# A two-layer hybrid step: w_in and the tables issued behind the first group's h, pooling means as own steps, one buffer for both norms, weight rings of four

**Profiler page.** How to read it: one execution, slowest core, us unless ns; L and a number is a source line. 1 busy time by engine, 2 the same in 40 slices (tenths; PEclk the granted TensorE clock), 3 DMA queues, 4 the chain that set the end, 5 groups by cost and what they waited for, 6 DMA issues and landing times.

```text
span 2756.0 us, 49659 instructions; the slowest of 8 cores (2743.8 to 2756.0 us)
## 1 busy us (share of the span) xinstructions
PE 2599.8 (94%) x14684; PEld 1289.9 (47%) x14684; DVE 1434.4 (52%) x3366; ACT 1399.7 (51%) x3338; POOL 751.8 (27%) x921
## 2 busy tenths in 40 slices
PE   3589999999999999998999999999999999999897
PEld 1245444444444445544555454444444444445554
DVE  2555454546464545553454646473746556464632
ACT  2445544545554545554455565564646455554543
POOL 4223223232312212322212231423223231323321
PEclk9699999999999999999999999999999999999999
DMA  7257997867575758576745344344444345354654
GB/s 144 37 108 123 200 205 165 222 165 192 156 189 148 198 160 213 158 190 167 223 159 172 127 131 153 123 154 127 151 123 145 131 123 161 115 166 135 180 173 163
DMA packets 158304, 432.37 MB, mean 157 GB/s; under 512 B 25760, under 2 KB 57632, under 8 KB 157216
## 3 DMA queue, kind: packets, MB, share of 16 engines
q1 hardware_dynamic: 132080, 358.07, 40.9%
q0 software_dynamic: 24672, 70.53, 17.2%
q10 hardware_dynamic: 1296, 0.63, 0.1%
HBM read 446.33 MB, written 78.77 MB: 191 GB/s over the span
## 4 chain that ended last, share of the span: by engine, by line
PE 80%; DVE 6%; DMA 4%; issue 4%; POOL 3%; ACT 1%; DVEq 0%; SPq 0%; POOLq 0%; ACTq 0%
PE ps_all L810 29%; PE ps_all L796 28%; PE ps_all L936 8%; PE ps_all L840 6%; PE ps_all L828 4%; PE ps_all L897 2%; POOL s_acc L1485 2%; DMA s_wdn<-w_dn 2%; PE ps_all L884 1%; PE ps_all L913 1%; DVE s_stat L1359 1%; DVE s_P L1236 1%; DMA s_wdn<-dn_bf 1%; DVE s_h L1389 1%; DMA s_h<-xT 1%
## 5 line engine op out<-in xcount | busy, mean ns | idle before, releaser
L796 PE MATMUL ps_all<-s_xm,s_wup 128*128 128x512 bf16 (+2 forms) x4608 | 1016.9, 363 | 23.3 <-DMA s_wup<-w_up 9.1
L810 PE MATMUL ps_all<-s_aT,s_wdn 128*128 128x512 bf16 (+2 forms) x4608 | 1012.7, 363 | 20.6 <-DVE s_h L1389 15.5
L1389 DVE TENSOR_TENSOR s_h<-s_h,ps_all 128x512 f32<-128x512 f32 (+2 forms) x720 | 461.2, 644 | 874.1 <-PE ps_all L810 705.8
L1148 ACT ACTIVATE ps_all<-ps_all 128x512 f32<-128x512 f32 (+2 forms) x576 | 317.9, 552 | 718.4 <-PE ps_all L796 717.6
L796 PEld LDWEIGHTS ps_all<-s_xm,s_wup 128*128 128x128 bf16 x4608 | 443.4, 98 | 479.2 <-issue 51.6
L810 PEld LDWEIGHTS ps_all<-s_aT,s_wdn 128*128 128x128 bf16 x4608 | 441.9, 98 | 482.2 <-issue 54.6
L1485 POOL TENSOR_TENSOR s_acc<-s_acc,s_sq 128x512 f32<-128x512 f32 (+2 forms) x270 | 319.0, 1182 | 275.8 <-ACT s_sq L1070 259.0
L1152 ACT ACTIVATE s_aT<-ps_all 128x512 bf16<-128x512 f32 (+2 forms) x576 | 324.6, 564 | 54.5 <-ACT ps_all L1148 2.2
L1070 ACT ACTIVATE s_sq<-s_h 128x512 f32<-128x512 f32 (+2 forms) x360 | 210.4, 594 | 227.8 <-DVE s_h L1389 133.5
L1127 ACT ACTIVATE s_P<-ps_all,s_stat 128x256 bf16<-128x256 f32 x520 | 240.4, 482 | 28.3 <-DVE s_stat L1366 28.1
L1485 POOL TENSOR_TENSOR s_acc<-s_sq 128x512 f32<-128x512 f32 (+2 forms) x45 | 53.1, 1179 | 688.5 <-ACT s_sq L1070 688.5
(11 more groups left out here) (122 smaller groups left out, 1740.2 us busy)
## 6 DMA issues: line engine op xcount, KB each, us to landing
s_wup<-up_bf SPq DMA_DIRECT2D x248, 512.0 KB, 4.0
s_wdn<-dn_bf SPq DMA_DIRECT2D x248, 512.0 KB, 4.6
s_wup<-w_up POOLq DMA_DIRECT2D x40, 512.0 KB, 10.9
s_wdn<-w_dn POOLq DMA_DIRECT2D x40, 512.0 KB, 11.5
s_h<-xT SPq DMA_DIRECT2D x40, 256.0 KB, 7.4
h_mid<-s_h SPq DMA_DIRECT2D x40, 256.0 KB, 9.6
s_h<-h_mid SPq DMA_DIRECT2D x40, 256.0 KB, 4.5
yT<-s_h SPq DMA_DIRECT2D x20, 512.0 KB, 3.1
```

Source lines behind the costliest of these rows:

```text
L796: r = pe.matmul(ps_t[u.bank][:, 0:g.n - g.c0], lhsT=wup_t[p % 3][:, k, (i % 2) * 128:(i % 2) * 128 + 128], rhs=x[:, k, g.c0:g.n], start=(k ...
L810: r = pe.matmul(ps_t[u.bank][:, 0:g.n - g.c0], lhsT=wdn_t[p % 3][:, fc, (c % 2) * 128:(c % 2) * 128 + 128], rhs=aT_t[S // 8 % 2][:, fc, 0: ...
L1148: act.activation(out=x, in_=x, func=AF.Relu).then_inc(A_RL, 1)
L1389: dve.tensor_tensor(out=h, in0=h, in1=ps_t[u.bank][:, 0:g.n - g.c0], op=ALU.add).then_inc(FREE[u.bank], 1)
```

**Starting point.**

| what | before |
| --- | --- |
| time, median of 3 runs | 2759.97 us |
| lowest and highest | 2759.32, 2779.82 us |
| profiled execution: time, its span | 2757.79 us, 2756.0 us |
| TensorE, VectorE, ScalarE, GpSimd busy | 94%, 52%, 51%, 27% |

**Computes.**

```python
def _project(h, g, w):
    xn = _rmsnorm(h, g)
    p = jnp.einsum('btd,de->bte', xn, w)        # columns: q | k | v | pool input u
...
def _pool_mix(u_all, pos_all, n_out, pool_w, pool_scale):
...
    for g, w in enumerate(POOL_WINDOWS):        # (2, 4, 8, 16), 128 columns each
...
        wsum = cs0[:, t_idx + 1, lo_c:hi_c] - cs0[:, lo, lo_c:hi_c]
        cnt = jnp.minimum(pos_all[t_idx] + 1, w).astype(jnp.float32)
        d = wsum / cnt[None, :, None] - uf[:, t_idx, lo_c:hi_c]
        outs.append(jnp.einsum('btc,ce->bte', d, pool_w[g].astype(jnp.float32)))
    out = jnp.concatenate(outs, axis=-1) * pool_scale.astype(jnp.float32)
    return out.astype(u_all.dtype)

def _mlp(h, g, w_up, w_down):
    xn = _rmsnorm(h, g)
    a = jax.nn.relu(jnp.einsum('btd,df->btf', xn, w_up))
    return jnp.einsum('btf,fd->btd', a * a, w_down)

def reference(...):                             # two layers; the sample rows do the same with a cache
...
        q, k, v, u = _project(hp, ln1[l], w_in[l])
        q = _rope(q, pos_p)
        k = _rope(k, pos_p)
        a = _prompt_attention(q, k, v, attn_sinks[l])     # window of 128, learned sinks
        pm = _pool_mix(u, pos_p, L, pool_w[l], pool_scale[l])
        hp = hp + jnp.einsum('bte,ed->btd', jnp.concatenate([a, pm], axis=-1), w_out[l])
        hp = hp + _mlp(hp, ln2[l], w_up[l], w_down[l])
...
    y_prompt = _rmsnorm(hp, ln_f)[:, N_META:]
```

**Modification.**

1. The three loads of w_in leave GpSimd's start and are issued after its second, third and fifth addition of the first group's squares; six tables (rope, masks, sinks, scales, counts) leave ScalarE's start and are issued after its last square of the first group.
2. VectorE's part of `w` and `ws` becomes the steps `me` and `ms`, with places of their own in the list, so other VectorE work can stand between the window sums and the mean. The next `u` waits for `me` as it waited for `w`.
3. The buffer of the first norm's rows (`xa`) goes. The two buffers of the second norm, by the parity of the group, hold the rows of both norms. The first norm of a group now waits for the last `up` of the group two before it, in place of all projections of the group before it; the second norm waits for the group's own projections.
4. The room goes to the weight rings: four pieces each in place of three. The planner's assumed landing of the first `u` goes from 33 to 40 us.

Left out of the diff: the same replacement of 3 by WR and of the buffers' names in the other places.

```diff
@@ -22,6 +22,7 @@
 WINS = (2, 4, 8, 16)
 NTOK = 16 + 2 * SEQ + 128
 NH = 3
+WR = 4
 NP = 16
 
 GROUPS = [
@@ -134,7 +135,7 @@
         self.clock = {"pe": 0.0, "act": 0.0, "dve": 0.0, "pool": 0.0}
         self.use, self.end, self.steps = {}, {}, []
         first = self.groups[0]
-        self.landing = {("sq", first, 1, 0): 12.0, ("qkv", first.tiles[0]): 25.0, ("u", first, 0): 33.0, ("fd", 0, 0): 82.0,
+        self.landing = {("sq", first, 1, 0): 12.0, ("qkv", first.tiles[0]): 25.0, ("u", first, 0): 40.0, ("fd", 0, 0): 82.0,
                         ("sq", self.groups[1], 1, 0): 54.0}
         self.nw = {}
         self.order()
...
-                    "w": [("pool", 0.5 + (0.2 + 0.0021 * n) * (1 + (st[2] if k == "w" else 0))), ("dve", 0.25 + n * 0.0021)],
-                    "ws": [("pool", 1.2 * (1 + (st[2] if k == "ws" else 0))), ("dve", 0.4)],
+                    "w": [("pool", 0.5 + (0.2 + 0.0021 * n) * (1 + st[2]))], "me": [("dve", 0.25 + n * 0.0012)],
+                    "ws": [("pool", 0.3 + 0.8 * (1 + st[2]))], "ms": [("dve", 0.4)],
                     "op": [("pe", n * 0.00338 + 0.02), ("dve", 0.15 + n * 0.00105)]}[k]
         if k == "sc" and st[1].g.i == 0:
...
@@ -219,11 +220,10 @@
             g, w = st[1], st[2]
             if k == "rs":
                 far = []
-                if w == 1 and g.i:
-                    o = self.groups[g.i - 1]
-                    far = [("qkv", t) for t in o.tiles] + [("u", o, f) for f in range(4)]
-                if w == 2 and g.i >= 2:
+                if w == 1 and g.i >= 2:
                     far = [("up", 32 * (g.i - 1) - 1)]
+                if w == 2:
+                    far = [("qkv", t) for t in g.tiles] + [("u", g, f) for f in range(4)]
                 return [("sq", g, w, 7)], far
             c = st[3]
             if k == "nx":
@@ -234,22 +234,23 @@
             return [("op", g, c)] if w == 2 else [("dn", 32 * g.i + 24 + c)] if w == 3 else [], far
         if k == "u":
             g, f = st[1], st[2]
-            o = [("w", g, f - 1)] if f else [("w", self.groups[g.i - 1], 3)] if g.i else []
+            o = [("me", g, f - 1)] if f else [("me", self.groups[g.i - 1], 3)] if g.i else []
             return o + [("nx", g, 1, 7)], [("u", g, f - 1)] if f else [("u", self.groups[g.i - 1], 3)] if g.i else []
-        if k in ("w", "ws"):
+        if k in ("w", "ws", "me", "ms"):
             g, f = st[1], st[2]
-            far = [("w", g, f)] if k == "ws" else []
-            if f:
-                far += [("w", g, f - 1)] + ([("ws", g, f - 1)] if g.sample else [])
-            if g.i:
-                o = self.groups[g.i - 1]
-                far += [("op", o, 7), ("w", o, 3)] + ([("ws", o, 3)] if o.sample else [])
-            return [("u", g, f)], far
+            o = self.groups[g.i - 1] if g.i else None
+            last = ("ms" if g.sample else "me", g, f - 1) if f else ("ms" if o.sample else "me", o, 3) if o else None
+            if k == "w":
+                return [("u", g, f)], [last] if last else []
+            if k == "ws":
+                return [("me", g, f)], []
+            far = [("op", o, 7)] if o else []
+            return [("w" if k == "me" else "ws", g, f)], far + ([last] if last else [])
         if k == "op":
             g, c = st[1], st[2]
             if c:
                 return [], [("op", g, c - 1)]
-            out = [("w", g, f) for f in range(4)] + [("ws", g, f) for f in range(4) if g.sample]
+            out = [("me", g, f) for f in range(4)] + [("ms", g, f) for f in range(4) if g.sample]
             out += [("sa", t, 3) if t.kind == "S" else ("pv", t) for t in g.tiles if not t.kv_only]
             return out + ([("fd", g.l, f) for f in range(4)] if g.m == 0 else []), []
         if k == "fd":
@@ -343,8 +344,10 @@
         for f in range(4):
             out.append((U0 + U1 * f, ("u", g, f)))
             out.append((U0 + 0.5 + U1 * f, ("w", g, f)))
+            out.append((U0 + 0.9 + U1 * f, ("me", g, f)))
             if g.sample:
-                out.append((U0 + 0.7 + U1 * f, ("ws", g, f)))
+                out.append((U0 + 1.0 + U1 * f, ("ws", g, f)))
+                out.append((U0 + 1.4 + U1 * f, ("ms", g, f)))
         for c in range(8):
             out.append((OP0 + OP1 * c, ("op", g, c)))
             out.append((OP0 + 0.5 + OP1 * c, ("sq", g, 2, c)))
...
@@ -528,9 +531,9 @@
                     extra.append((at["qkv", t] - 40 if T < 2 else at["sv", t, T - 2], 2 + T, ("lv", t, T)))
         for p in range(total):
             g, q = self.groups[p // NP], p % NP
-            if p + 3 < total:
-                extra.append((at["up", 2 * p + 1] + 1, 1, ("wu", p + 3)))
-                extra.append((at["dn", 2 * p + 1] + 1, 1, ("wd", p + 3)))
+            if p + WR < total:
+                extra.append((at["up", 2 * p + 1] + 1, 1, ("wu", p + WR)))
+                extra.append((at["dn", 2 * p + 1] + 1, 1, ("wd", p + WR)))
             if stored_in(q) == g.i:
                 extra.append((at["up", 2 * p], 2, ("su", p)))
                 extra.append((at["dn", 2 * p], 2, ("sd", p)))
...
@@ -648,11 +651,10 @@
         return stack.enter_context(nc.semaphore(name))
 
     h_t = sbn("h", NH, [128, 8, 512])
-    xa_t = sb("xa", [128, 8, 512], BF16)
-    xm_t = sbn("xm", 2, [128, 8, 512], BF16)
+    x_t = sbn("x", 2, [128, 8, 512], BF16)
     mix_t = sb("mix", [128, 8, 512], BF16)
-    wup_t = sbn("wup", 3, [128, 8, 256], BF16)
-    wdn_t = sbn("wdn", 3, [128, 8, 256], BF16)
+    wup_t = sbn("wup", WR, [128, 8, 256], BF16)
+    wdn_t = sbn("wdn", WR, [128, 8, 256], BF16)
     aT_t = sbn("aT", 2, [128, 8, 512], BF16)
     win_t = sb("win", [128, 8, 1280], BF16)
     wout_t = sb("wout", [128, 8, D], BF16)
...
@@ -752,9 +754,9 @@
 
         return 4 * t.l + T
 
-    def norm_x(g, w):
-
-        return xa_t if w == 1 else xm_t[g.i % 2]
+    def norm_x(g):
+
+        return x_t[g.i % 2]
 
     def x_done(e, g, w, k):
 
...
@@ -1187,12 +1189,6 @@
         act.dma_start(out=ones_t[:], in_=ones_d).then_inc(D_ONES, 16)
         act.dma_start(out=ident_t[:], in_=ident_d).then_inc(D_ID, 16)
         act.dma_start(out=gain_t[:], in_=gain_d).then_inc(D_GAIN, 16)
-        act.dma_start(out=rope_t[:], in_=rope_d).then_inc(D_ROPE, 16)
-        act.dma_start(out=masks_t[:, 0:3], in_=masks_d[:, 0:3]).then_inc(D_MASK, 16)
-        act.dma_start(out=sinkb_t[:], in_=sinkb).then_inc(D_SINK, 16)
-        act.dma_start(out=pscale_t[:], in_=pscale).then_inc(D_PSC, 16)
-        act.dma_start(out=rc_t[:], in_=rcount_d).then_inc(D_RC, 16)
-        act.dma_start(out=sinkc_t[:], in_=sinkc).then_inc(D_SINKC, 16)
         act.wait_ge(V_INIT, 1)
         for s in STEPS:
             k = s[0]
@@ -1200,6 +1196,13 @@
                 up(s[1])
             elif k == "sq":
                 square(s[1], s[2], s[3])
+                if s == ("sq", groups[0], 1, 7):
+                    act.dma_start(out=rope_t[:], in_=rope_d).then_inc(D_ROPE, 16)
+                    act.dma_start(out=masks_t[:, 0:3], in_=masks_d[:, 0:3]).then_inc(D_MASK, 16)
+                    act.dma_start(out=sinkb_t[:], in_=sinkb).then_inc(D_SINK, 16)
+                    act.dma_start(out=pscale_t[:], in_=pscale).then_inc(D_PSC, 16)
+                    act.dma_start(out=rc_t[:], in_=rcount_d).then_inc(D_RC, 16)
+                    act.dma_start(out=sinkc_t[:], in_=sinkc).then_inc(D_SINKC, 16)
             elif k == "rs":
                 rstd(s[1], s[2])
             elif k == "u":
...
@@ -1241,15 +1244,13 @@
                 dve.wait_ge(A_R, m + 1)
                 if m == 0:
                     dve.wait_ge(D_GAIN, 16)
-                if w == 1 and g.i:
-                    o = groups[g.i - 1]
-                    far = [use["qkv", t][1] for t in o.tiles] + [use["u", o, f][0] for f in range(4)]
-                    for b in far:
+                if w == 1 and g.i >= 2:
+                    filled(use["up", 32 * (g.i - 1) - 1][0])
+                if w == 2:
+                    for b in [use["qkv", t][1] for t in g.tiles] + [use["u", g, f][0] for f in range(4)]:
                         filled(b)
-                if w == 2 and g.i >= 2:
-                    filled(use["up", 32 * (g.i - 1) - 1][0])
             h = h_t[g.slot][:, c, 0:g.n]
-            out = h if w == 3 else norm_x(g, w)[:, c, 0:g.n]
+            out = h if w == 3 else norm_x(g)[:, c, 0:g.n]
             i = 4 if w == 3 else 2 * g.l + w - 1
             r = dve.scalar_tensor_tensor(out=out, in0=h, scalar=gain_t[:, i, c:c + 1], in1=ps_t[u.bank][:, 0:g.n], op0=ALU.mult, op1=ALU.mult)
             if c < 7:
@@ -1445,9 +1446,9 @@
                 add_h(s[1], s[2], use[s][0])
             elif k == "nx":
                 normed(s[1], s[2], s[3])
-            elif k == "w":
+            elif k == "me":
                 mean(s[1], s[2])
-            elif k == "ws":
+            elif k == "ms":
                 mean_s(s[1], s[2])
             elif k == "qkv":
                 rope(s[1])
...
```

(80 more changed lines are left out.)

8 lines of the change are left out of this document (4 added, 4 removed).

**Outcome.**

| what | before | after |
| --- | --- | --- |
| time, median of 13 runs each, on the same chips | 2759.86 us | 2745.45 us |
| profiled execution: slowest core's span | 2756.0 us | 2743.2 us |
| spans of the eight cores | 2743.8 to 2756.0 us | 2731.1 to 2743.2 us |

A forecast was written before the change was run, and what follows sets the result against it. The prediction took TensorE to bound the kernel from about 340 us on, with gains mainly in the first 160 us. Its terms, 5 + 7 + 8 = 20 us, took 2760 to 2740 us, range 2718 to 2764.

The forecast's parts named there:

- the start: First 160 us: h alone ahead lands 8 us sooner, but w_in lands last and gates the projection; 5 us remain.
- the own steps and the shared buffers: First group's attention: VectorE works while waiting for GpSimd, second group's projection fills TensorE's gaps; 7 us together.
- the rings: Weight loads: a fourth pair lands while queues are idle after 100 us; 8 of 12.8 us of TensorE's waits saved.
- the long dense part: After about 340 us, TensorE busy nearly all the time: changes of a few microseconds either way.
- The strongest rival: Later mean frees pooling rows later; output projections wait 2 us more in 18 groups: 36 lost, 2776 us; no chance given.

**Why the prediction was right, and which term of it was not.**

The prediction said 2740 us, as a sum of 5 us from the start, 7 us from the own steps and the shared buffers, and 8 us from the rings. Measured were 2745.45 us, 14.6 us faster in place of 20.

**Main cause.** The gain comes mainly from the transfers of the first 340 us: a fourth pair of weight pieces, which lands in a time in which with rings of three no weight load is under way (92.5 to 137.4 us on one core), and the first h that no longer shares the DMA engines with w_in and the tables. Three pairs of kernels that differ in one thing alone show each. Going from three to four pieces took 8.3 us off with own steps and late loads (w_in and the tables behind h; ratio 0.9977 to 0.9947), 10.2 us with joined means and late loads (0.9976 to 0.9939), and 6.3 us with own steps and early loads (0.9991 to 0.9968). Issuing w_in and the tables behind h took off 5.8 us with own steps (0.9968 to 0.9947), 5.5 us with joined means (0.9959 to 0.9939), and 3.9 us with own steps and rings of three (0.9991 to 0.9977). One such difference is uncertain by some 4 to 7 us, an estimate from the two intervals; the agreement of three carries it. With neither, own steps and shared buffers took 2.5 us off, so both transfers together account for 12.1 of the 14.6 us. With both and the means joined, the kernel was 16.8 us faster; its interval, 0.9922 to 0.9955, overlaps that of the full change, 0.9934 to 0.9961.

**The start, 5 us forecast: right in the time and in the mechanism, with one size off.** The prediction had h land 8 us sooner and w_in take 3 of them back. On one core h landed 12.7 us sooner (11.3 us in place of 24.0), and a piece of it took 5.7 us in place of 11.8. In the median core the first projection then started 7.7 us earlier (24.1 us in place of 31.9), but waited for w_in in its middle, so that its first tile was done 5.7 us earlier (31.6 us in place of 37.3). The trace shows that a load of h takes longer with the others beside it; the Trainium skill's page "DMA: Bandwidth & Descriptors", section "Queues, rings and completion order", says that each DMA engine takes turns between the queues that have work for it, packet by packet, and the halved landing time of a load on SyncE's queue, once GpSimd's loads are gone from beside it, agrees with that. One thing was not foreseen: the early start is passed on only by an order in which nothing near the front wants w_in's last part, which now lands 2 to 5 us later (34.4 us in place of 31.9 on one core, 35.7 in place of 30.6 on another). With late w_in and rings of four but the old order of work, the first projection came 7.8 us earlier and the first output projection not at all (121.9 us against 121.3). The late tables were not run apart from the late w_in.

**The rings, 8 us forecast: right.** Measured were 6.3 to 10.2 us. TensorE's waits for weights before 340 us fell from 12.8 to 1.6 us on the slowest cores; with late w_in, joined means and rings of three they were 10.6 us on one core, with rings of four 1.1 us.

**The own steps and the shared buffers, 7 us forecast: the step that failed.** Alone they took 2.5 us off (0.9991, with 0.9981 to 1.0001), and with late loads and rings of four, joining the means again cost nothing (0.9939 against 0.9947). The step's first half was right: VectorE's waits for GpSimd in front of the first group's means (9.1 us) went, and the first output projection started 9.1 us earlier than with the means joined and all else as changed (108.4 against 117.5 us). But I took a gain at the first group for a gain at the end. The own steps change the planner's order in all 18 groups, and the prediction set "a few microseconds either way" for the long dense part and counted none. The lead over the kernel before fell from 21.5 us at the start of the fourth group's MLP to 13.9 us at the sixth's, and by as much in all five kernels with own steps; in the kernels with joined means it stood still there. In that stretch, between 560 and 880 us, TensorE idles 6.1 us where it idled 0.1, on waits for VectorE's normalised probabilities. Behind it the new order loses and wins in turn: TensorE idles 9.7 us between 1300 and 1450 us, where it idled 4.0 and the clock never fell, and 5.3 in place of 10.8 between 1150 and 1300. The forecast that the second group's projection would fill TensorE's gaps wasn't met either: on the trace it starts behind the first output projection, as before.

**The strongest rival, a later mean that delays each group's output projection by 2 us, 2776 us in all: wrong.** TensorE's idle time behind 340 us rose by 4 us over all groups (66.4 against 62.3 us on the slowest cores), not by 36.

What stays open: why the planner's assumed landing of the first u, 40 in place of 33 us, decides between 14.6 us and nothing when the means are own steps (0.9947 against 0.9997). It costs only 1.2 us at the first output projection, but the same number also moves 236 steps between the sixth and the ninth group's MLP, where on one core TensorE then stood 9.2 us for the sample rows' caches in place of 2.5, and on average over six cores spent 16.5 us at 1.2 GHz in place of 5.7 between 1150 and 1300 us. What makes up the other half of the loss, between the first output projection and the third group, was not isolated; 63 of the moved steps lie there. Open too is whether the own steps keep a few microseconds: over the whole span TensorE's idle time was 134.0 us with them and 140.1 with the means joined, one execution each, while the times show no gain. What the shared buffers do by themselves wasn't run either; with the old landing and joined means the planner's order with them is the same as without, and the room that they free is what the fourth pieces need.

**What to carry to other kernels.**

A kernel that is dense nearly from end to end can still wait for transfers at its start. There the order of issue alone, with the same bytes, was worth 4 to 6 us of 2760 here: send ahead alone what the first instruction needs, and give the weights' ring the depth to use the time in which the queues stand idle. Read a gain from the end of the kernel and not from the first mark that moves: a static order that wins 9 us in the first group can lose 8 of them three to five groups later. Where a planner's constant decides the order, time several values of it before crediting the idea that it belongs to.

**What the runs showed of the hardware that was not expected.**

- A transfer of 12.94 us stands in the chain of the new kernel as it did in the old (13.05 us), while TensorE's wait for weights fell from 12.8 to 1.6 us: a DMA piece of the chain can overlap with work, and its length was no measure of what a deeper ring would save.
- Short waits can cost TensorE twice, as idle time and at the lower clock behind it. In the kernel whose first u was assumed to land at 33 us, TensorE's 12.6 us of idle time between 1150 and 1300 us came with 16.5 us at 1.2 GHz; the change had 5.3 us of idle time and 5.7 us at that level.
- The eight cores of one execution differ with the same program: in the median of twelve executions of the change the spans lay 19 us apart, in that of eight with rings of three 21 us. The profiled executions, 12 us (2731.1 to 2743.2) and 22 us (2730.6 to 2752.9) apart, alone would have suggested that the ring's depth sets the spread.
